# Where the tiles of a gMLP output stage and of an attention stage lie in the on-chip buffer

### What is the reference?

```python
def chunk_gmlp(h, w_in, v_gain, w_s, b_s, w_out):
    ...
    u, v = jnp.split(jax.nn.gelu(h @ w_in), 2, axis=-1)
    v = rmsnorm(v, v_gain).reshape(B, nc, GM_CHUNK, GM_GROUPS, GM_GROUP_DIM)
    causal = jnp.tril(jnp.ones((GM_CHUNK, GM_CHUNK), dtype=w_s.dtype))
    sv = jnp.einsum('gts,bcsgd->bctgd', w_s * causal, v) + b_s.T[:, :, None]
    return (u * sv.reshape(B, S, GM_WIDTH)) @ w_out

def dsa_attention(h, rope_q, rope_i, w_in, w_out):
    ...
        logits = jnp.einsum('btgrd,btkgd->btgrk', qg, k_sel).astype(jnp.float32) * scale
        logits = jnp.where(valid[:, :, None, None, :], logits, -jnp.inf)
        prob = jax.nn.softmax(logits, axis=-1).astype(v.dtype)
        o = jnp.einsum('btgrk,btkgd->btgrd', prob, v_sel)
```

### What was edited?

In gout the tiles upto (512 bytes per partition), ssv and rv (32 bytes each) move from ahead of v, u and zT to behind the last tile of the stage. In att a tile of 112 words (448 bytes) that nothing reads or writes is put ahead of all others.

```diff
@@ stage_gmlp_out
         wsT = sb("wsT", [P, GM_GROUPS, P])
-        upto = sb("upto", [P, P])
-        ssv, rv = sb("ssv", [P, NT]), sb("rv", [P, NT])
         v = sb("v", [P, 2, HW])
         u = sb("u", [P, 2, HW])
         zT = [sb(f"zT_{n}", [P, KH, P], F32R) for n in ("hi", "lo")]
...
         bs = sb("bs", [P, GM_GROUPS])
+        upto = sb("upto", [P, P])
+        ssv, rv = sb("ssv", [P, NT]), sb("rv", [P, NT])
@@ stage_attend
     with ctx:
+        sb("apart", [P, 112])
         causal = sb("causal", [P, 2, 2 * P])
```

### Where does the old version spend its time?

The page is one execution under the profiler, slowest core; times in us unless marked ns, Lnnn a source line. Parts: engine busy times, 40 slices in busy tenths (PEclk is TensorE's granted clock), DMA queues, the critical chain, the costliest instruction groups (busy, mean ns, idle before and its releaser), DMA issues. The chain is left out here.

```text
span 2902.7 us, 31350 instructions
## 1 busy us (share of the span) xinstructions
PE 2664.5 (92%) x11888; PEld 2071.4 (71%) x11890; DVE 1873.7 (65%) x2504; ACT 1538.9 (53%) x1705; POOL 182.3 (6%) x160
## 2 busy tenths in 40 slices
PE   6999989994999999988979998598968999999998
PEld 5888868883888888866845443354856888888877
DVE  4112243536888988866443888764447989888964
ACT  4122120223787888766233555454317888788764
POOL 0000000001111111100000000100001111111100
PEclk8999989996999999998999999799978999999999
DMA  3223253216999999975011000000238999999851
GB/s 143 105 77 109 77 200 107 87 59 247 362 383 384 383 384 380 376 297 218 15 42 58 1 29 1 10 1 25 73 135 307 382 379 381 386 387 389 331 217 51
DMA packets 129828, 578.86 MB, mean 199 GB/s; under 512 B 29072, under 2 KB 33296, under 8 KB 75024
## 3 DMA queue, kind: packets, MB, share of 16 engines
q1 hardware_dynamic: 108080, 534.88, 48.4%
q0 software_dynamic: 19296, 33.60, 3.1%
q10 hardware_dynamic: 2304, 8.39, 0.7%
HBM read 549.52 MB, written 63.96 MB: 211 GB/s over the span
## 5 line engine op out<-in xcount | busy, mean ns | idle before, releaser
L1423 DVE TENSOR_TENSOR exp_w_lo<-experts_raw,exp_w_hi 128x2048 fp32r<-128x2048 f32 x400 | 909.4, 2289 | 145.3 <-ACT exp_w_hi L1420 136.8
L1420 ACT CAST exp_w_hi<-experts_raw 128x2048 fp32r<-128x2048 f32 x400 | 763.5, 1913 | 178.6 <-PE exp_ph L355 94.3
L353 PE MATMUL exp_ph<-exp_w_hi,exp_xT_hi 128*128 128x512 f32 x1200 | 477.5, 398 | 10.9 <-DVE exp_xT_lo L1411 10.6
L355 PE MATMUL exp_ph<-exp_w_hi,exp_xT_lo 128*128 128x512 f32 x1200 | 471.0, 393 | 0.0
L354 PE MATMUL exp_ph<-exp_w_lo,exp_xT_hi 128*128 128x512 f32 x1200 | 469.8, 392 | 0.0
L353 PE MATMUL exp_py<-exp_w_hi,exp_small 128*128 128x512 f32 x672 | 271.9, 405 | 16.1 <-DVE exp_small L1417 8.2
L353 PEld LDWEIGHTS exp_ph<-exp_w_hi,exp_xT_hi 128*128 128x128 f32 x1200 | 227.7, 190 | 57.8 <-DVE exp_xT_lo L1411 11.8
L355 PE MATMUL exp_py<-exp_w_hi,exp_small 128*128 128x512 f32 x672 | 264.9, 394 | 0.0
L354 PE MATMUL exp_py<-exp_w_lo,exp_small 128*128 128x512 f32 x672 | 264.2, 393 | 0.0
L355 PEld LDWEIGHTS exp_ph<-exp_w_hi,exp_xT_lo 128*128 128x128 f32 x1200 | 226.8, 189 | 48.9
L354 PEld LDWEIGHTS exp_ph<-exp_w_lo,exp_xT_hi 128*128 128x128 f32 x1200 | 227.3, 189 | 45.7
(11 more groups left out here) (334 smaller groups left out, 3909.7 us busy)
## 6 DMA issues: line engine op xcount, KB each, us to landing
experts_raw<-in_moe_w SPq DMA_DIRECT2D x400, 1024.0 KB, 7.9
gm_in_chunks<-in_a_w_in SPq DMA_DIRECT2D x8, 2048.0 KB, 8.6
gmlp_rows<-gin_act_out SPq DMA_DIRECT2D x64, 256.0 KB, 2.0
gout_v<-gmlp_rows SPq DMA_DIRECT2D x16, 512.0 KB, 5.0
gout_u<-gmlp_rows SPq DMA_DIRECT2D x16, 512.0 KB, 3.9
gout_raw<-in_a_w_out SPq DMA_DIRECT2D x16, 512.0 KB, 8.1
experts_raw<-in_ple_w_gate SPq DMA_DIRECT2D x8, 1024.0 KB, 6.6
at_in_chunks<-in_b_w_in SPq DMA_DIRECT2D x4, 2048.0 KB, 9.5
```

What stands on the lines that cost most here:

```text
L353: nc.tensor.matmul(out, x[0], w[0], start=first, stop=False)
L355: return nc.tensor.matmul(out, x[1], w[0], start=False, stop=last)
L1420: return nc.scalar.copy(w_hi[:, slot], raw[:, source])
L1423: return nc.vector.tensor_tensor(w_lo[:, slot], raw[:, source], w_hi[:, slot].bitcast(F32), ALU.subtract)
```

### How fast was the old version?

| quantity | value |
|---|---|
| median of three runs | 2902.28 us (2900.92 to 2907.21) |
| the profiled execution's own time | 2904.49 us |
| its span | 2902.7 us |
| TensorE (PE) busy | 2664.5 us, 92% |
| its weight loads (PEld) busy | 2071.4 us, 71% |
| VectorE (DVE) busy | 1873.7 us, 65% |
| ScalarE (ACT) busy | 1538.9 us, 53% |
| gout's large product, three lines of 256 matmuls | 105.8 + 101.8 + 101.6 us |
| att's values, 144 matmuls | 74.1 us |

### Faster or slower?

The kernel needs nearly the same time, 0.2% less.

| | before | after |
|---|---|---|
| median of 14 runs each | 2903.43 us (2899.28 to 2908.69) | 2897.22 us (2893.89 to 2899.73) |
| ratio, with its 95% interval | | 0.998 (0.9972 to 0.9987) |
| span of the profiled execution | 2902.7 us | 2897.9 us |
| first to last start of gout's large matmuls | 414.6 to 654.5: 240.0 us | 415.5 to 650.6: 235.1 us |
| first logits to last value matmul of att | 1850.2 to 2023.0: 172.8 us | 1844.4 to 2017.2: 172.9 us |

The interval means 3.8 to 8.1 us of 2903. In the profiled executions the gout stage gives back 4.9 us, and attention nothing. The differences of starts in this document are taken before rounding.

What follows compares the result with a forecast made beforehand. TensorE was taken to bound the gMLP output stage; 768 matmuls x 6.6 ns = 5.1 us, cut to 4.9 for waits, with nothing for attention, gave 2902.3 - 4.9 = 2897.4 us, range 2892.5 to 2902.5.

Steps and rivals of the forecast that it cites:

- TensorE bounds the stage: gMLP output stage: TensorE busy 112.18 of 115 us and 121.74 of 125 us, so matmul savings shorten the span almost equally.
- The size, 6.6 ns a matmul: gout: starts 233.3 ns apart against gin's 226.7; removing the offset saves 6.6 ns on each of 768 matmuls, 5.1 us.
- Attention gets nothing: Attention: logits and value matmuls both take 0.43 us; even 3 ns on 144 value matmuls gives 0.4 us; nothing counted.
- The other side: Transposes or attention operands: lost separation costs 144 value and 192 logits matmuls 30 ns each, about 2907 us; slower 0.06.
- The sum: Whole kernel: 5.1 us, cut to 4.9 for waits at gout's start and end, taken off 2902.3 gives 2897.4 us.
- within 0.2%: Whole kernel: time changes by at most 0.2%, chance 0.56, against 0.38 for faster by more; forecast gain 0.17%.
- multiple of 512 bytes: gin and gout: operands this far apart are in step; the 64-byte offset in gout was blamed for 6.6 ns a matmul.

### Why was the prediction right?

The cause of the gain is the distance in the buffer between the operand that TensorE holds (zT) and the one that streams past (hi and lo). At 64 bytes beside a multiple of 512, the fp32r matmuls of the gMLP output stage (gout) stood 233.3 ns from one another in a long row; with both in step it is 226.7 ns. With zT alone displaced again, by 32 bytes, 233.3 ns came back; with everything in the stage displaced by 64 bytes together, it stayed at 226.7 ns.

- *TensorE bounds the stage, so time off its matmuls shortens the span almost one for one.* It held in the main: 768 x 6.67 ns = 5.1 us, and the stage went from 240.0 to 235.1 us, 4.9 us. But these 4.9 us are not the matmuls' distances alone. The matmuls run in rows of 48 or 24 without a pause; in the rows behind the first one 5.6 us went away, of which some 1.4 us are a stretch in which the clock fell to its lower level (a granted clock of 0.66 between 640 and 645 us) in the profiled execution of the kernel before. The first row took 0.6 us longer; TensorE's idle time ahead of the first of the three matmuls rose from 3.9 to 5.0 us, for the weights above all. So the distances gave some 4.2 us, and 3.9 us by a kernel with zT displaced by 32 bytes, whose clock did not fall in the stage.
- *The size, 6.6 ns a matmul, from the distance of starts in the stage ahead (gin, 226.7 ns, operands in step) against gout (233.3 ns).* It held. The two stages issue the same instructions, and the one difference that was named turned out to be the cause.
- *Attention gets nothing.* It held: 172.8 us before and 172.9 us after, and with attention's pad put into the kernel before and nothing else the kernel took 1.0003 of the time (0.9993 to 1.0012). The value matmuls, fp32 and not fp32r, took 0.43 us each with their operands 64 bytes out of step as well as in step. The forecast's working took for granted what it was to show, since it split the difference between four logits and two value matmuls as if both had one pace; with the 0.59 us that one of them lasts taken off, (1.88 - 0.59) / 3 and 1.02 - 0.59 us do both give 0.43 us.
- *The other side, some other pair brought out of step.* It did not come: eight transposes of u took 1.03 us and eight spatial matmuls 1.89 us in the stage before and after.
- *The sum.* 2897.4 us was forecast, 2897.22 us measured, but the closeness owes something to chance: 4.9 us were taken off a median of three, 2902.3 us; by 14 runs each the medians are 6.2 us apart, and the interval goes from 3.8 to 8.1 us. The medians lie 0.21% apart, just past the 0.2% mark, and the forecast had given "within 0.2%" the larger chance; the interval, 0.13 to 0.28%, leaves that open. The 4 us or so that the distances account for lie at the lower end of it. Whether the rest is scatter is open: the profiles of the three kernels with a fall of the clock within gout all had zT, or a part of it, out of step, but a fourth such kernel showed none, and one profile of each does not settle it.
- *Where the prediction's picture was too narrow:* it said "multiple of 512 bytes" for what is in step. Displaced by 256 bytes the stage lost nothing (226.7 ns), so the condition is weaker than the one that the tiles were placed by.

The Trainium skill's page "SBUF — State Buffer", section "Who interferes with whom", gives TensorE two independent read ports, one for the streaming operand and one for the load of the held one. The traces agree in that the load of the next block begins with the matmul ahead of it and takes its 188 ns (median) in gout before and after; they add that the matmuls' distance still depends, by 6.7 ns or 3%, on where the two operands lie to one another.

### What carries over to other kernels?

Read the distance from start to start in a long undisturbed row of matmuls, not the mean duration, and compare it between stages that issue the same instruction: 233.3 against 226.7 ns pointed to the cause and gave the size ahead of the change. Where a tile of a few words stands among large ones, put it behind them; here that cost nothing that was measured, and it keeps the operands of fp32r products in step (distances of 0 and 256 bytes modulo 512 were good, 32 and 64 were not). A change of 5 us in 2,900 needs rounds, or a reading of its own stage: 14 single executions of the kernel before spread over 9.4 us. Before two lengths of a stage are subtracted, compare the granted clock in short windows: an average of 0.98 in both hid a fall that was worth 1.4 us in one of them.

### What did the runs show of the hardware?

- At a granted clock of 1.00, back-to-back fp32r matmuls of 128x512 stood 226.7 ns apart with their operands in step and 233.3 ns apart with 64 bytes between the operands' addresses modulo 512; 32 bytes brought the upper value in full.
- 256 bytes brought the lower one. 128 bytes, and steps between, were not tried.
- With one of two held tiles displaced by 64 bytes, two thirds of the loss appear (693.3 ns a block between 680.0 and 700.0), although that tile is the held operand of one matmul in three, and 10 of the 13 ns stand behind that matmul. Whether it is the load or the held block that gets into the stream's way, and why, stays open.
- The fp32 value matmuls of attention showed no such dependence on a 64-byte displacement (0.43 us apart with and without it).
- In the profiled execution of the kernel before, the clock fell to its lower level in the middle of the stage, behind a wait of 1.05 us, and the matmuls stood 0.43 us apart there. A wait of the same length in the kernel with all of gout moved by 64 bytes had no such fall behind it.
